# Order of turns and a softmax in two parts, in the attention of a two-block kernel's second layer

### What does this kernel compute?

```python
def _attention_mixer(h_lat, h_ctx, w_in, q_gain, k_gain, sink, w_out, ...):
    q_l = _rms_norm(heads(p_l[..., :qd]), q_gain)      # p_l = h_lat @ w_in
    ...
    s_win = einsum(qb, kb) * scale                     # masked to a window
    s_ctx = einsum(qb, k_c) * scale
    probs = softmax(concatenate([s_win, s_ctx, sink_col], -1), -1)
    o_l = einsum(p_win, vb) + einsum(p_ctx, v_c)
    return (o_l * silu(g_l)) @ w_out
...
x = x + gt_l * y_l                                     # first block ends
h = rms_norm(x, norm_in_g)                             # second block starts
proj = h @ w_in_2
```

### What was edited?

In groups 0 to 2, `z(3)` moves ahead of `tr(0)`, `next_q(0)` ahead of `pv(0)`, and `sc(3)` behind `pv(1)`, on all three engines; on VectorE `sc(3)` then stands behind the rotation of the next queries (`q_rotate`), and on ScalarE behind `next_swap(0)` and ahead of the eviction `tr(2)`. In group 3 VectorE's softmax is split into `sc_top` (mask, maximum) and `sc_probs` (sum, reciprocal, scale) and the gate into `pv_gate` and `pv_low`, with other work between; the pairs of `attn_out(2)` are spread over the heads' turns, `z(3)`'s two halves enclose `pv(2)` and `tr(3)`, and the first two pairs of `attn_out(3)` take their first three heads before the fourth. `x2_lows(1)` moves into `attn_out(3)`, and the mean for the second block one `bv` chunk later. No product and no transfer is added or dropped.

```diff
         def next_q(h):
             if not last:
                 tile(("aq", kv + 1, h), LAT)
-        def attn_out(kv):
-            for n in range(KT // 2):
+        def attn_out(kv, *pairs):
+            for n in pairs:
                 pair(("attn_out", kv, n), FIRST["attn_out", kv] + n, LAT, (m.a_o_hi, m.a_o_lo),
                      ready=[s["o_lo"].at("a", kv, k) for k in range(4)] if n == 0 else None)
+
+        def first_pairs(kv, pairs):
+
+            outs = {}
+            for ks in (range(3), range(3, 4)):
+                for n in pairs:
+                    if n not in outs:
+                        outs[n] = [bank("attn_out", kv, n, j)[:, LAT] for j in range(2)]
+                    wh, wl = weights(FIRST["attn_out", kv] + n)
+                    for k in ks:
+                        pe.wait_ge(*s["o_lo"].at("a", kv, k))
+                        for j in range(2):
+                            w = slice(k * 2 * P + j * P, k * 2 * P + (j + 1) * P)
+                            mm = product(outs[n][j], (wh[:, w], wl[:, w]), (m.a_o_hi[:, k, LAT], m.a_o_lo[:, k, LAT]),
+                                         k == 0, k == 3)
+                    if ks[0] == 3:
+                        mm.then_inc(s.mm, 1)
         if kv == 0:
             z(0)
         z(1)
...
         if not last:
             z(2)
             sc(1)
+            z(3)
             tr(0)
-            z(3)
+            next_q(0)
             pe.wait_ge(*s["v_set"].at("a", kv))
             pv(0)
             sc(2)
-            next_q(0)
             tr(1)
-            sc(3)
             next_q(1)
             pv(1)
+            sc(3)
             tr(2)
             next_q(2)
             pv(2)
...
             tile(("az", kv + 1, 0), LAT)
             q_means(kv + 1)
             if kv < ATTN_KV - 2:
-                attn_out(kv)
+                attn_out(kv, *range(8))
         else:
+            def pv2_tr3(half):
+                if half == 0:
+                    pv(2)
+                    tr(3)
             sc(1)
-            attn_out(kv - 1)
+            attn_out(kv - 1, 0, 1, 2, 3, 4)
             tr(0)
+            attn_out(kv - 1, 5)
             pe.wait_ge(*s["v_set"].at("a", kv))
             pv(0)
             sc(2)
-            z(2)
+            attn_out(kv - 1, 6)
             tr(1)
+            attn_out(kv - 1, 7)
             pv(1)
             sc(3)
-            z(3)
+            z(2)
             tr(2)
-            pv(2)
-            tr(3)
+            tile(("az", kv, 3), LAT, between=pv2_tr3)
             pv(3)
-            attn_out(kv)
+            first_pairs(kv, (0, 1))
+            attn_out(kv, *range(2, 8))
 
 
     for n in range(2):
...
             if n == 0:
                 pe.wait_ge(*s["h_lo"].at("x2", 2 * c + 1))
             values_chunk(("bv", n), outs, c)
-            if (n, c) == (0, 1):
+            if (n, c) == (0, 2):
                 mean("x2", LAT)
                 out = bank("x2_means")
                 for t in range(2):
...
         if not last:
             z(2)
             sc(1)
+            z(3)
             tr(0)
-            z(3)
+            next_q(0)
             pv(0)
             sc(2)
-            next_q(0)
             tr(1)
-            sc(3)
             next_q(1)
             pv(1)
+            next_swap(0)
+            sc(3)
             tr(2)
-            next_swap(0)
             next_q(2)
             pv(2)
             tr(3)
...
             if kv < ATTN_KV - 2:
                 attn_out(kv, *range(8))
         else:
-            attn_out(kv - 1, 0, 1, 2)
+            attn_out(kv - 1, 0)
             sc(1)
-            attn_out(kv - 1, 3, 4, 5, 6, 7)
+            attn_out(kv - 1, 1, 2, 3, 4)
             tr(0)
+            attn_out(kv - 1, 5, 6)
+            sc(2)
+            tr(1)
+            attn_out(kv - 1, 7)
+            act.wait_ge(s.mm, DONE[FIRST["attn_out", kv - 1] + 7])
             pv(0)
-            sc(2)
-            z(2)
-            tr(1)
             pv(1)
             sc(3)
-            z(3)
+            z(2)
             tr(2)
             pv(2)
             tr(3)
+            z(3)
             pv(3)
             attn_out(kv, *range(8))
             x2_parts(7)
...
     for n in range(2):
         for c in range(8):
             weights_to(FIRST["bv", n] + c)
-            if (n, c) == (0, 2):
+            if (n, c) == (0, 3):
                 act.wait_ge(*s["meaned"].at("x2_means"))
                 act.activation(m.x2_rstd[:, :], psum("x2_means")[:, 0:2], ACT.Sqrt, bias=m.eps[:, 0:1]
                                ).then_inc(*banks.up("x2_means"))
...
     def k_norm(n, after):
         norm(("ak", n), n % 2, m.a_k[:, n, :], m.a_k[:, n:n + 1, LAT], m.gains[:, 1:2], after)
 
-    def softmax(what, x, width, numbers, mask, sink, rstd=None):
+    def softmax(what, x, width, numbers, mask, sink):
+        softmax_top(what, x, width, numbers, mask, sink)
+        softmax_probs(what, x, width, numbers, sink)
+
+    def softmax_top(what, x, width, numbers, mask, sink, rstd=None):
 
 
         for qt, w in enumerate(width):
...
                     i = dve.scalar_tensor_tensor(out=here, in0=scored, scalar=rstd[:, qt:qt + 1], in1=mask[:, qt, a0:a1],
                                                  op0=ALU.mult, op1=ALU.add)
                 i.then_inc(*banks.up("s", *what, qt, a0))
-        top, neg, total, inv, es = (numbers[:, 2 * n:2 * n + 2] for n in range(5))
+        top, neg = (numbers[:, 2 * n:2 * n + 2] for n in range(2))
         for qt, w in enumerate(width):
             for a0 in range(0, w, 512):
                 dve.wait_ge(*banks.at("s", *what, qt, a0))
...
             dve.tensor_scalar(top, top, sink, None, ALU.max).then_inc(*step.up())
             dve.wait_ge(*step.now())
         dve.tensor_scalar(neg, top, -1.0, None, ALU.mult).then_inc(*s["shifted"].up(*what))
+
+    def softmax_probs(what, x, width, numbers, sink):
+
+        total, inv, es = (numbers[:, 2 * n:2 * n + 2] for n in range(2, 5))
         dve.wait_ge(*s["exped"].at(*what))
         if sink is not None:
             dve.tensor_tensor(total, total, es, ALU.add).then_inc(*step.up())
...
         i.then_inc(*s["probs"].up(*what))
 
     def gated(what, n, g, gate_of, out_hi, out_lo, key, low):
+        gate_only(what, n, g, gate_of)
+        gated_low(g, out_hi, out_lo, key, low)
+
+    def gate_only(what, n, g, gate_of):
 
         dve.wait_ge(*s["pv"].at(*what, n))
         dve.wait_ge(*banks.at(*gate_of))
         dve.scalar_tensor_tensor(out=g, in0=psum("pv", *what, n)[:, LAT], scalar=0.5, in1=g, op0=ALU.mult, op1=ALU.mult
                                  ).then_inc(*banks.up("pv", *what, n))
+
+    def gated_low(g, out_hi, out_lo, key, low):
+
         dve.wait_ge(*s["y_hi"].at(*key))
         dve.tensor_tensor(out_lo, g, out_hi.bitcast(F32), ALU.subtract).then_inc(*s[low].up(*key))
 
...
         def z(h):
             silu(("az", kv, h), m.a_g[:, h, :])
 
+        def sc_top(h):
+            softmax_top(("a", kv, h), m.a_s[h % 2], (T, T), m.a_numbers[h % 2], m.mask1, m.sinks[:, h:h + 1], m.q_rstd[:, h, :])
+
+        def sc_probs(h):
+            softmax_probs(("a", kv, h), m.a_s[h % 2], (T, T), m.a_numbers[h % 2], m.sinks[:, h:h + 1])
+
         def sc(h):
-            softmax(("a", kv, h), m.a_s[h % 2], (T, T), m.a_numbers[h % 2], m.mask1, m.sinks[:, h:h + 1], m.q_rstd[:, h, :])
+            sc_top(h)
+            sc_probs(h)
+
+        def pv_gate(h):
+            gate_only(("a", kv, h), 0, m.a_g[:, h, :], ("az", kv, h))
+
+        def pv_low(h):
+            gated_low(m.a_g[:, h, :], m.a_o_hi[:, h, :], m.a_o_lo[:, h, :], ("a", kv, h), "o_lo")
 
         def pv(h):
-            gated(("a", kv, h), 0, m.a_g[:, h, :], ("az", kv, h), m.a_o_hi[:, h, :], m.a_o_lo[:, h, :], ("a", kv, h), "o_lo")
+            pv_gate(h)
+            pv_low(h)
 
         def next_q(h):
             if not last:
...
                 dve.wait_ge(s.mm, DONE[FIRST["attn_out", kv] + n])
                 for j in range(2):
                     add_out(("attn_out", kv, n, j), 2 * n + j, (0,), 1)
+                if kv == ATTN_KV - 1 and n in (4, 6):
+                    x2_lows(n // 2 - 2)
                 if kv == ATTN_KV - 1 and n:
                     x2_squares(n - 1)
-                if (kv, n) == (ATTN_KV - 1, 4):
-                    x2_lows(0)
         if kv == 0:
             z(0)
         z(1)
         dve.wait_ge(*s["q_rstd"].at(kv))
-        sc(0)
         if not last:
+            sc(0)
             z(2)
             sc(1)
             z(3)
+            next_q(0)
             pv(0)
             sc(2)
-            next_q(0)
-            sc(3)
             next_q(1)
             pv(1)
             q_rotate(kv + 1, 0)
+            sc(3)
             next_q(2)
             pv(2)
             next_q(3)
...
             if kv < ATTN_KV - 2:
                 attn_out(kv, *range(8))
         else:
-            attn_out(kv - 1, 0, 1, 2)
-            sc(1)
-            attn_out(kv - 1, 3, 4, 5, 6, 7)
```

(24 more changed lines are left out.)

### What does the profiler show before the change?

The page is one execution under the profiler, slowest core; times in us unless marked ns, Lnnn a source line. Parts: engine busy times, 40 slices in busy tenths (PEclk is TensorE's granted clock), DMA queues, the critical chain, the costliest instruction groups (busy, mean ns, idle before and its releaser), DMA issues.

```text
span 3153.9 us, 47451 instructions
## 1 busy us (share of the span) xinstructions
PE 3096.9 (98%) x19672; PEld 2736.8 (87%) x19672; DVE 1995.0 (63%) x3330; ACT 1283.1 (41%) x1854; POOL 0.2 (0%) x4
## 2 busy tenths in 40 slices
PE   8999999999999999999999999999999999999998
PEld 6777788888888888888877889988999999999998
DVE  5643465757666676676767577778776655555555
ACT  5543232232323223232246455556554444444443
POOL 0000000000000000000000000000000000000000
PEclk9999999999999999999999999999999999999999
DMA  9954543434434343343423244436555455556564
GB/s 371 335 209 174 187 143 118 147 113 146 135 127 128 126 154 127 131 137 117 159 85 108 94 138 136 151 127 212 171 185 180 159 178 167 182 194 194 190 197 148
DMA packets 152149, 511.02 MB, mean 162 GB/s; under 512 B 15616, under 2 KB 32128, under 8 KB 151168
## 3 DMA queue, kind: packets, MB, share of 16 engines
q1 hardware_dynamic: 147984, 497.23, 47.5%
q10 hardware_dynamic: 3952, 10.77, 0.9%
HBM read 503.72 MB, written 4.21 MB: 161 GB/s over the span
## 4 chain that ended last, share of the span: by engine, by line
PE 91%; DVE 4%; ACT 3%; DMA 1%; issue 1%; ACTq 0%; SPq 0%; DVEq 0%
PE bank L670 29%; PE bank L672 29%; PE bank L671 29%; PE bank L730 1%; DMA raw<-stream 1%; DVE w_lo L1813 1%; PE bank L953 1%; ACT w_hi L1200 1%; PE bank L899 1%; ACT a_s L1519 0%; DVE a_s L2260 0%; PE bank L944 0%; ACT a_s L1461 0%; PE bank L913 0%; PE bank L932 0%
## 5 line engine op out<-in xcount | busy, mean ns | idle before, releaser
L670 PE MATMUL bank<-h_hi,w_hi 128*128 128x256 f32 (+1 forms) x4032 | 1252.6, 311 | 5.3 <-DVE h_lo L2179 4.6
L672 PE MATMUL bank<-h_hi,w_lo 128*128 128x256 f32 (+1 forms) x4032 | 1238.1, 307 | 0.0
L671 PE MATMUL bank<-h_lo,w_hi 128*128 128x256 f32 (+1 forms) x4032 | 1237.7, 307 | 0.0
L1813 DVE TENSOR_TENSOR w_lo<-raw,w_hi 128x1024 fp32r<-128x1024 f32 x732 | 885.9, 1221 | 406.9 <-ACT w_hi L1200 404.3
L1200 ACT ACTIVATE w_hi<-raw 128x1024 fp32r<-128x1024 f32 x732 | 764.8, 1056 | 853.4 <-PE bank L672 754.4
L670 PEld LDWEIGHTS bank<-h_hi,w_hi 128*128 128x128 f32 x4032 | 757.8, 188 | 61.3 <-issue 17.8
L671 PEld LDWEIGHTS bank<-h_lo,w_hi 128*128 128x128 f32 x4032 | 757.8, 188 | 46.1 <-issue 3.1
L672 PEld LDWEIGHTS bank<-h_hi,w_lo 128*128 128x128 f32 x4032 | 757.6, 188 | 42.9
L670 PE MATMUL bank<-w_hi,h_hi 128*128 128x512 f32 x704 | 283.9, 403 | 17.1 <-DVE w_lo L1813 11.0
L672 PE MATMUL bank<-w_hi,h_lo 128*128 128x512 f32 x704 | 276.2, 392 | 0.0
L671 PE MATMUL bank<-w_lo,h_hi 128*128 128x512 f32 x704 | 275.9, 392 | 0.0
(11 more groups left out here) (274 smaller groups left out, 3047.7 us busy)
## 6 DMA issues: line engine op xcount, KB each, us to landing
raw<-stream SPq DMA_DIRECT2D x912, 512.0 KB, 4.2
raw_h<-stream SPq DMA_DIRECT2D x24, 512.0 KB, 12.1
res<-tokens_in ACTq DMA_DIRECT2D x4, 1024.0 KB, 7.8
vg<-mem_in SPq DMA_DIRECT2D x8, 256.0 KB, 8.6
c_rows<-cond_rows SPq DMA_DIRECT2D x4, 512.0 KB, 4.8
h_hi<-mem_kv ACTq DMA_DIRECT2D x2, 1024.0 KB, 9.5
out<-res SPq DMA_DIRECT2D x4, 512.0 KB, 3.0
mem_kv<-qk ACTq DMA_DIRECT2D x1, 1024.0 KB, 4.0
```

Source lines behind the costliest of these rows:

```text
L670: pe.matmul(out, sh, mh, start=start, stop=False, **checks)
L671: pe.matmul(out, sh, ml, start=False, stop=False, **checks)
L672: return pe.matmul(out, sl, mh, start=False, stop=stop, **checks)
L1813: dve.tensor_tensor(in_quarters(m.low(raw)[:, :]), m.raw[SLOT[raw]], in_quarters(m.w_hi[slot][:, :]).bitcast(F32), ALU.subtract).then_inc( ...
```

### How long did it take before?

| | before |
|---|---|
| time, median of 3 runs (lowest to highest) | 3156.0 us (3153.84 to 3156.38) |
| the profiled execution's own time / its span | 3155.58 us / 3153.9 us |
| TensorE busy (matmul) | 3096.9 us, 98% of the span |
| VectorE / ScalarE busy | 1995.0 us (63%) / 1283.1 us (41%) |
| chain that ended last, by engine | TensorE 91%, VectorE 4%, ScalarE 3%, DMA 1%, issue 1% |
| 1825 to 1845 us (group 0): TensorE busy, granted clock | 16.15 of 20 us, 1.00 |
| 2060 to 2080 us (group 3): TensorE busy, granted clock | 16.94 of 20 us, 0.91 |
| 2100 to 2120 us (group 3): TensorE busy, granted clock | 16.28 of 20 us, 1.00 |
| 2140 to 2160 us (group 3 to `bv`): TensorE busy, granted clock | 17.98 of 20 us, 0.91 |

### What did the forecast say?

TensorE was taken to bound the kernel. Gains of about 16 us against about 12 us of new waits gave 3156 - 16 + 12 = 3152 us, range 3144 to 3160 us.

### Faster or slower?

New time over old: 1.0018, so close to no change.

The changed kernel takes 3161.32 us, median of 17 runs (3159.56 to 3163.63), against 3155.62 us of the kernel before on the same chips (3152.47 to 3158.76). The ratio is 1.0018, 95% interval 1.0012 to 1.0024: slower by 5.7 us, small but clear. The profiled span is 3161.4 us, against 3153.9 us.

The account below looks back on a forecast made before the run.

Parts of the forecast that it names:

- TensorE bounds the kernel: Whole kernel: TensorE is busy for 98% of the span, so what it saves after the second layer shortens the whole.
- The last group's gain: Group 3: filling waits of 3.7, 3.1 and 2.0 us and ending two half-speed losses of 1.6 us gains about 11 us.
- the residual wait of 1.5 us: Last group: some 1.5 us of new waits remain after its three waits are filled.
- The waits saved in the first groups: Group 0: z tile covers 2.0 us, projection 1.9 us; groups 1 and 2: 0.6 us each.
- The new wait ahead of the third head's outputs: Groups 0 to 2: chain 11.5 us against cover 7.7 us, so pv(2) waits nearly 4 us each, about 12 us.
- the slower end: Each new wait also drops the clock, 1.6 us three times; last group gains half: 3163 us; 0.17 for over 0.2% slower.

### Why was the prediction wrong?

The forecast was 3152 us, in a range of 3144 to 3160 us, with a time within 0.2% of the one before as the likeliest class; the kernel takes 3161.3 us, 5.7 us slower than before. That is still within 0.2% (ratio 1.0018), but on the other side of the forecast: a gain of 12 us and a loss of 18 us largely cancel. The main cause is one line's place. In the first three groups VectorE rotates the next queries ahead of the fourth head's softmax, so that softmax comes late, ScalarE evicts the third head's transposes only behind its exponential, and TensorE waits 4.4 to 4.8 us for them in each group and then works at half speed. With the rotation put back behind that softmax, and nothing else touched, the kernel took 3142.6 us, 18.7 us less.

Point by point:

- That TensorE bounds the kernel and its saved time shortens the whole: right. With the first three groups' order put back and only the last group changed, the kernel took 3143.3 us, 12.2 us less than before, and the trace's waits and half-speed stretches of the last group were gone.
- The last group's gain, put at 11 us: 12.2 us. Right, and the residual wait of 1.5 us that was allowed for measured 1.3 us.
- The waits saved in the first groups, put at 5 us: 5.0 us of them stood in that same run. But 2.4 us came back in group 0 as waits for weights that VectorE had not yet split, which the prediction did not have: the query projection that was moved forward to fill a wait needs weights that VectorE splits only behind the second head's softmax (the split starts at 1840.0 us, TensorE waits until 1841.3 us).
- The new wait ahead of the third head's outputs, found by adding up the chain from the end of the second head's outputs (gate, shifts, rotation, softmax up to the exponential, eviction): right in kind and place, nearly 4 us forecast, 4.4 to 4.8 us measured. The chain in group 1 was 13.0 us, not 11.5 us (the terms given add up to 11.6): VectorE was not free when the second head's outputs ended, but was still splitting weights and taking in the query, and began the gate 1.2 us later.
- The step that failed: the half speed behind the new waits was left out of the likeliest case and stood only in the sentence on the slower end, with 1.6 us each. Filling the waits with about 4 us of unneeded matmuls, which changes the clock and not the chain, took 6.9 us off the kernel, 2.3 us a group; by the trace of the changed kernel the half speed takes 2.7 to 2.9 us a group. The prediction had read from the trace before that waits of 3.1 and 2.0 us were followed by half speed and had counted its return as a gain in the last group; the same had to be charged to three waits of 4 us. With 1.6 us each the forecast would have been 3157 us, so the price was low as well.
- That the slower end, put at 3163 us, lies near the measured time is partly luck: its other half, a last group that gives back only half of its 11 us, did not happen.

With the sizes measured, the sum closes: the last group -12.2, the first groups' old waits -5.0, the waits for weights +2.4, the three new waits +13.6, the half speed +6.9, together +5.7 us, and 5.7 us were measured. That it closes to the tenth is partly luck. By the traces the first three groups took 239.0 us before and 258.0 us after, 19.0 us more, where the four terms of these groups give 17.9; with 8.4 us for the half speed behind the three waits, as the changed kernel's trace has it, they give 19.4. The filled run's 6.9 us is a net figure, because there a shorter wait in group 0 was followed by half speed, about 1.7 us lost. The same stretch at half speed stands in the run with the rotation put back. With it the first three groups took 238.3 us, so even without the late softmax their new order won nothing clear: 3142.6 us for the kernel, against 3143.3 us with their old order.

That the fault lay in the order on ScalarE alone was also tried: with the eviction moved ahead of the exponential, the kernel took 3155.4 us, and the wait reappeared as 9.4 us ahead of the fourth head's transposes, which need the late softmax.

The Trainium skill, "TensorE: Matmul & The Clock Gate", section "What's actually happening", says that a gate ahead of the array lets through half or all of the clock, by how busy the engine has been. The trace agrees: the granted clock fell to 0.50 behind the wait of 4.8 us, and stayed at 1.00 at that place in the run with filled waits.

### What carries over to other kernels?

When an item moves in one engine's in-order list, add up the chain through every engine between the two ends of the cover, and look at what else stands in the list at that place, here a rotation that waits on shifts made by another engine; a side task with slack belongs behind the work that the critical engine waits for. Charge a new wait of TensorE with the half speed behind it, at no less than the price that waits already show in the trace before. In a change of many parts, put parts and single lines back: here one part won 12 us, another lost 18 us, and the whole looked like a small loss.

### What did the runs show of the hardware?

A wait of TensorE of 1.99 us and one of 1.86 us, in group 0 of the kernel before, left the granted clock at 1.00, while one of 2.02 us, ahead of `bv`, was followed by 0.58 over the next 4.1 us; so waits of almost one length did and did not end in half speed, and an estimate by the length of a wait alone was unsure. Even one and the same wait, 2.07 us for weights in group 0, left the clock at 1.00 in the changed kernel's trace and was followed by 0.64 over the next 3.6 us with the rotation put back. The waits of 3.0 to 4.8 us in this layer's traces were all followed by half speed: one in the last group before, three in the changed kernel, three with the eviction moved ahead. Unneeded float32 products, about 4 us of them in a wait of 4.4 to 4.8 us, made the program faster by 2.3 us each time. A float32 product of 256 columns shows as two matmul records of about 0.215 us each, and runs at 0.43 us.
